# Fixed on-chip addresses, inputs of each stage loaded by the stage before, and four cache pages of a group taken a quarter of the sequence apart

## The diff under test

- Every SBUF tensor gets a fixed address. A new class `Handed` holds the tensors and semaphores that one stage fills and the next one reads.
- The last part of each stage issues the first loads of the next: q, k, v and the linear branch's input of tiles 0 and 1 for the prompt's attention; own rows, constants, page numbers and the first four page groups for the samples; w_out and tiles 0 and 1 for the output projection; the first w_gate and w_up tile; the first half of w_down.
- In the projection the whole raw chunk of w_in is held, and lo is written over it; likewise for w_out. The loads at the program's start are in another order.
- The first `gate_up_lo` is computed by VectorE.
- A page group is pages g, g+8, g+16, g+24 of a sample (before: 4g to 4g+3). The four pages' windowed sums then go to the four 32-partition quarters of `cmp_ps`, one after the other.

```diff
+def place(nc, name, at, shape, dtype=F32):
+    with ExitStack() as below:
+        if at > SBUF_FROM:
+            below.enter_context(nc.sbuf_tensor(f"below_{name}", [P, (at - SBUF_FROM) // 4], F32))
+        return below.enter_context(nc.sbuf_tensor(name, shape, dtype))
+class Area:
+    def __init__(self, nc, at, end=SBUF_TO):
+        self.nc, self.at, self.end = nc, at, end
+    def sb(self, name, shape, dtype=F32):
+        words = 1
+        for n in shape[1:]:
+            words *= n
+        made = place(self.nc, name, self.at, shape, dtype)
+        self.at += -(-words * 4 // 64) * 64
+        assert self.at <= self.end, (name, self.at, self.end)
+        return made
+KEPT_AT = 17088
+TABLES_AT = 22208
+WORK_AT = 30720
+RING_AT = 116992
+UPPER_AT = 149760
+OWN_AT = 213248
+NORMED_AT = 17088
+HIDDEN_AT = 86720
+UP_AT = 182528
+UP_RAW_AT = 221120
...
-        w_raw = [sb(f"w_in_raw{n}", [P, 2, BANK]) for n in range(2)]
-        w_hi = [sb(f"w_in_hi{n}", [P, KT, BANK], F32R) for n in range(2)]
-        w_lo = [sb(f"w_in_lo{n}", [P, KT, BANK], F32R) for n in range(2)]
+        w_hi_1 = sb("w_in_hi1", [P, KT, BANK], F32R)
+        w_raw_1 = sb("w_in_raw1", [P, KT, BANK])
+        w_lo_1 = place(nc, "w_in_lo1", WORK_AT + 2 * KT * TOKENS * 4 + KT * BANK * 4, [P, KT, BANK], F32R)
...
+        w_raw_0 = sb("w_in_raw0", [P, KT, BANK])
+        w_lo_0 = place(nc, "w_in_lo0", UPPER_AT, [P, KT, BANK], F32R)
+        w_hi_0 = sb("w_in_hi0", [P, KT, BANK], F32R)
+        w_raw, w_hi, w_lo = [w_raw_0, w_raw_1], [w_hi_0, w_hi_1], [w_lo_0, w_lo_1]
...
             def load_w(c, pair):
-                load = c * (KT // 2) + pair
-                if load >= 2:
-                    sp.wait_ge(w_lo_ready, 2 * load - 2)
+                if c >= 2 and pair == 0:
+                    ring.wait_filled(sp, "main", (c - 1) * TILES - 1)
                 to = 0
                 for at, cols in CHUNKS[c]:
-                    sp.dma_start(w_raw[load % 2][:, :, to:to + cols],
+                    sp.dma_start(w_raw[c % 2][:, 2 * pair:2 * pair + 2, to:to + cols],
                                  a["w_in"][0, 2 * pair * P:(2 * pair + 2) * P, at:at + cols].rearrange(
-                                     "(k p) n -> p k n", p=P)).then_inc(w_landed[pair], 16)
+                                     "(k p) n -> p k n", p=P)).then_inc(w_landed[c % 2][pair], 16)
                     to += cols
...
+            def hand_over(i):
+                n = i % 2
+                ring.wait_filled(sp, "main", GLA_G * TILES - 1)
+                sp.wait_ge(q2_stored[n], 16 * PROMPT_TILES // 2)
+                for place_ in range(2):
+                    sp.wait_ge(k2_stored[place_], 16 * PROMPT_TILES)
+                sp.wait_ge(log_a_stored[n], 16 * PROMPT_TILES // 2)
+                for place_ in range(Y_PLACES):
+                    sp.wait_ge(y_stored[place_], 16 * sum(stores_of(m) for m in range(
+                        place_, GLA_G * TILES + i + 1, Y_PLACES)))
+                handed.load_attention(sp, scratch[:4], i)
+                handed.load_gla(sp, scratch[:4], i)
...
             load_x(1)
             load_w(0, 2)
             load_w(0, 3)
+            load_x(2)
+            load_w(1, 0)
             sp.dma_start(q_gain[:, :, :], a["q_norm"].rearrange("l (a d) -> l a d", a=1).to_broadcast(
                 [P, HEADS, HD])).then_inc(consts_landed, 16)
             sp.dma_start(k_gain[:, :, :], a["k_norm"].to_broadcast([P, 3, HD])).then_inc(consts_landed, 16)
             sp.dma_start(gla_gain[:, :], a["gla_norm"].to_broadcast([P, DV])).then_inc(consts_landed, 16)
             sp.dma_start(w_a2[:, :], a["w_a2"][0]).then_inc(consts_landed, 16)
             sp.dma_start(b_a[:, :], a["b_a"]).then_inc(consts_landed, 16)
-            load_w(1, 0)
-            load_w(1, 1)
             sp.wait_ge(cleared, 1)
             for which in range(2):
                 for j in range(P // CMP_BLOCK):
                     sp.dma_start(cmp_w[j * CMP_BLOCK:(j + 1) * CMP_BLOCK, which, j:j + 1],
                                  a["cmp_pos_w"][0, which].rearrange("(c a) -> c a", a=1),
                                  allow_slow_non_contiguous=True).then_inc(consts_landed, 16)
+            for pair in range(1, KT // 2):
+                load_w(1, pair)
             for m, (c, i) in enumerate(STEPS):
-                if c == 0 and i + 2 < TILES:
+                if c == 0 and 1 <= i and i + 2 < TILES:
                     load_x(i + 2)
-                if i in (2, 4) and c + 1 < len(CHUNKS):
-                    load_w(c + 1, i // 2 + 1)
-                if i in (6, 8) and c + 2 < len(CHUNKS):
-                    load_w(c + 2, i // 2 - 3)
+                if c and i < KT // 2 and c + 1 < len(CHUNKS):
+                    load_w(c + 1, i)
                 if m >= 2:
                     if STEPS[m - 2][0] in (GLA_QK, GLA_V) or STEPS[m - 2][1] == PROMPT_TILES:
                         store(m - 2)
...
                     store_k2(m - 3)
                 if m >= 5 and z_of(m - 5):
                     store_log_a(STEPS[m - 5][1])
+                if m - 3 >= GLA_G * TILES and m - 3 < GLA_G * TILES + 2:
+                    hand_over(m - 3 - GLA_G * TILES)
...
+class Handed:
+    def __init__(self, nc, sem):
+        for_attention = Area(nc, UPPER_AT, OWN_AT)
+        self.q2 = [for_attention.sb(f"q2_in{n}", [P, HEADS, P], F32R) for n in range(2)]
+        self.k_all = [for_attention.sb(name, [P, KV_HEADS, 2, SEQ], F32R) for name in ("k_slc", "k_win")]
+        self.v_all = for_attention.sb("v_all", [P, PROMPT_TILES, 2, KV_HEADS * HD])
+        self.gla_in = [for_attention.sb(f"gla_in{n}", [P, GLA_COLS]) for n in range(2)]
...
+        for_samples = Area(nc, OWN_AT)
+        self.own_rows = for_samples.sb("sample_rows_sb", [SAMPLE_ROWS, SAMPLE_COLS])
+        self.page_numbers = for_samples.sb("page_numbers", [1, DEC_BATCH * N_PAGES], I32)
+        self.sample_consts = for_samples.sb("sample_consts_sb", [P, CONST_COLS])
+        self.rest_at = for_samples.at
+        self.page = place(nc, "pages", RING_AT, [P, PAGE_PLACES * PAGE_GROUP, 4 * KV_HEADS * HD])
...
+        self.w_out_raw = place(nc, "w_out_raw", UPPER_AT, [P, KT, D_MODEL])
+        for_output = Area(nc, RING_AT, UPPER_AT)
+        self.mix_in = [for_output.sb(f"mix_in{n}", [P, D_MODEL]) for n in range(2)]
+        self.x_res = [for_output.sb(f"x_res{n}", [P, D_MODEL]) for n in range(2)]
...
+        self.up_raw = place(nc, "gate_up_raw", UP_RAW_AT, [P, 2, KT, P])
...
+        self.down_raw0 = place(nc, "down_raw0", UP_AT, [P, FT // 2, 2 * P])
...
+    def load_attention(self, sp, scratch, i):
+        q2_rows, k2_rows, v_rows, gla_in_rows = scratch
+        n = i % 2
+        sp.dma_start(self.q2[n][:, :, :].rearrange("p h t -> p (h t)").bitcast(F32), q2_rows[i]).then_inc(
+            self.q_landed[n], 16)
+        for branch in range(2):
+            sp.dma_start(self.k_all[branch][:, :, :, i * P:(i + 1) * P].bitcast(F32),
+                         k2_rows[i, :, branch, :].rearrange("p (v a t) -> p v a t", v=KV_HEADS, a=2)).then_inc(
+                             self.k_landed[n], 16)
+    def load_gla(self, sp, scratch, i):
+        q2_rows, k2_rows, v_rows, gla_in_rows = scratch
+        n = i % 2
+        sp.dma_start(self.gla_in[n][:, :], gla_in_rows[i]).then_inc(self.gla_landed[n], 16)
+        sp.dma_start(self.v_all[:, i, :, :], v_rows[i].rearrange("p (s c) -> p s c", s=2)).then_inc(
+            self.v_landed[n], 16)
+    def load_page_group(self, nc, sp, a, place_, n):
+        _, numbers = nc.values_load_multi_w_load_instructions(
+            self.page_numbers[0:1, bass.ds(n, PAGE_GROUP)], engines=(mybir.EngineType.SP,), min_val=0,
+            max_val=a["cache_nsa_kv"].shape[1] - 1)
+        for j, number in enumerate(numbers):
+            slot = place_ * PAGE_GROUP + j
+            sp.dma_start(self.page[:, slot, :], a["cache_nsa_kv"][0, bass.ds(number, 1)].rearrange(
+                "a p s h d -> (a p) (s h d)")).then_inc(self.page_landed[slot], 16)
+    def load_samples(self, nc, sp, a, sample_rows):
+        for b in range(DEC_BATCH):
+            sp.dma_start(self.page_numbers[:, b * N_PAGES:(b + 1) * N_PAGES].rearrange("a (g j) -> a g j",
+                                                                                      j=PAGE_GROUP),
+                         a["page_table"][b:b + 1, :].rearrange("a (j g) -> a g j", j=PAGE_GROUP),
+                         allow_slow_non_contiguous=True).then_inc(self.pages_landed, 16)
+        sp.dma_start(self.own_rows[:, :], sample_rows[:, :]).then_inc(self.own_landed, 16)
+        sp.dma_start(self.sample_consts[:, :], a["sample_consts"]).then_inc(self.consts_landed, 16)
+    def load_mix(self, sp, mix_T_rows, i):
+        sp.dma_start(self.mix_in[i % 2][:, :], mix_T_rows[i]).then_inc(self.mix_landed[i % 2], 16)
+    def load_x(self, sp, x_rows, i):
```

(137 more changed lines are left out.)

224 lines of the change are left out of this document (96 added, 128 removed).

## The computation

```python
def trunk_layer(x, q_pos, past_kv, win_buf, gla_s0, ln_mix, w_in, ...):
    h = rms_norm(x, ln_mix)
    q, kv, gate, gq, gk, gv, gg, ga = jnp.split(h @ w_in, SPLIT_POINTS, axis=-1)
    ...
    o_c, p_c = compressed_branch(q, q_pos, full[:, :, 0], full[:, :, 1], cmp_pos_w, slopes)
    idx = select_blocks(p_c, q_pos, L)
    o_s = selected_branch(q, q_pos, idx, full[:, :, 2], full[:, :, 3], slopes)
    ...
    x = x + jnp.concatenate([o_nsa.astype(x.dtype), o_g], axis=-1) @ w_out
    h2 = rms_norm(x, ln_ffn)
    x = x + (jax.nn.silu(h2 @ w_gate) * (h2 @ w_up)) @ w_down
    return x, new_rows, new_win, s_new

def compressed_branch(q, q_pos, k_c, v_c, w_pos, slopes):
    ...
    kc = jnp.einsum('bnckd,c->bnkd', kb, w_pos[0])   # 32 rows of the cache weighted into one block
    vc = jnp.einsum('bnckd,c->bnkd', vb, w_pos[1])
```

## Baseline

| what | value |
|---|---|
| median of three runs | 2070.01 us (2068.39 to 2070.65) |
| the profiled execution | 2080.76 us, its span 2079.0 us |
| TensorE matmul busy (PE) | 1879.6 us, 90% of the span |
| VectorE, ScalarE, GpSimd busy | 988.9, 635.8, 461.9 us |
| DMA | 199.78 MB, mean 96 GB/s |
| PE idle ahead of `up_bank` (L2782), released by GpSimd `gate_up_lo` | 15.2 us, once |
| PE idle ahead of `down_bank` (L2969), released by GpSimd `normed_lo` | 12.8 us, once |
| one `gate_up_lo` on GpSimd (L2815) | 4616 ns |
| issue to landing, median: `gate_up_raw` of w_gate, w_up; `down_raw`; `w_in_raw` | 4.0, 5.2; 6.2; 4.0 us |
| 700 to 750 us | PE busy 19.56 us, granted clock 0.65 |
| 800 to 1040 us | PE busy 231.29 us, granted clock 1.00, DMA share 0.71 |
| 1040 to 1140 us | PE busy 58.27 us, granted clock 0.66 |

### Its profile

How to read it: one execution, slowest core, us unless ns; L and a number is a source line. 1 busy time by engine, 2 the same in 40 slices (tenths; PEclk the granted TensorE clock), 3 DMA queues, 4 the chain that set the end, 5 groups by cost and what they waited for, 6 DMA issues and landing times. The chain is left out here.

```text
span 2079.0 us, 32719 instructions
## 1 busy us (share of the span) xinstructions
PE 1879.6 (90%) x12023; PEld 1657.6 (80%) x12023; DVE 988.9 (48%) x1933; ACT 635.8 (31%) x1373; POOL 461.9 (22%) x439
## 2 busy tenths in 40 slices
PE   4999997799999579999856959999999999799998
PEld 3878785688888446777635849999999999799998
DVE  3745115678888224344313543444454444443443
ACT  3424221566666221232212111111111110344543
POOL 1422103211111321222100102121111210344543
PEclk8999998899999889999957989999999999899999
DMA  4334321321110467877416312112111110221220
GB/s 130 129 120 134 96 64 44 132 92 62 52 52 11 142 235 233 287 258 236 149 29 163 122 53 61 40 40 56 45 40 40 40 52 9 93 80 51 79 71 21
DMA packets 157994, 199.78 MB, mean 96 GB/s; under 512 B 15602, under 2 KB 103812, under 8 KB 157764
## 3 DMA queue, kind: packets, MB, share of 16 engines
q1 hardware_dynamic: 146260, 178.82, 27.8%
q10 hardware_dynamic: 8736, 10.55, 1.5%
q0 software_dynamic: 2896, 9.05, 1.1%
HBM read 163.25 MB, written 39.27 MB: 97 GB/s over the span
## 5 line engine op out<-in xcount | busy, mean ns | idle before, releaser
L2782 PE MATMUL up_bank<-normed_lo,gate_up_hi 128*128 128x384 f32 (+1 forms) x1056 | 345.4, 327 | 15.2 <-POOL gate_up_lo L2815 15.2
L2784 PE MATMUL up_bank<-normed_hi,gate_up_lo 128*128 128x384 f32 (+1 forms) x1056 | 345.3, 327 | 0.0
L2783 PE MATMUL up_bank<-normed_hi,gate_up_hi 128*128 128x384 f32 (+1 forms) x1056 | 345.2, 327 | 0.0
L2782 PEld LDWEIGHTS up_bank<-normed_lo,gate_up_hi 128*128 128x128 f32 x1056 | 199.2, 189 | 15.3 <-POOL gate_up_lo L2815 15.3
L2783 PEld LDWEIGHTS up_bank<-normed_hi,gate_up_hi 128*128 128x128 f32 x1056 | 199.1, 189 | 0.0
L2784 PEld LDWEIGHTS up_bank<-normed_hi,gate_up_lo 128*128 128x128 f32 x1056 | 199.1, 189 | 0.0
L2815 POOL TENSOR_TENSOR gate_up_lo<-gate_up_raw,gate_up_hi 128x2048 fp32r<-128x2048 f32 x22 | 101.6, 4616 | 400.1 <-ACT gate_up_hi L2791 400.1
L2988 DVE TENSOR_TENSOR normed_lo<-hidden,normed_hi 128x1088 fp32r<-128x1088 f32 x89 | 116.1, 1310 | 156.0 <-ACT normed_hi L2922 156.0
L2969 PE MATMUL down_bank<-normed_lo,normed_hi 128*128 128x384 f32 x528 | 174.0, 330 | 13.1 <-POOL normed_lo L2954 12.8
L2954 POOL TENSOR_TENSOR normed_lo<-down_raw,normed_hi 128x256 fp32r<-128x256 f32 x88 | 135.0, 1538 | 189.0 <-ACT normed_hi L2930 189.0
L2971 PE MATMUL down_bank<-normed_hi,normed_lo 128*128 128x384 f32 x528 | 174.9, 331 | 0.0
(11 more groups left out here) (354 smaller groups left out, 3470.0 us busy)
## 6 DMA issues: line engine op xcount, KB each, us to landing
pages<-in_cache_nsa_kv SPq DMA_DIRECT2D x256, 256.0 KB, 4.1
gate_up_raw<-in_w_gate SPq DMA_DIRECT2D x22, 512.0 KB, 4.0
gate_up_raw<-in_w_up SPq DMA_DIRECT2D x22, 512.0 KB, 5.2
down_raw<-in_w_down SPq DMA_DIRECT2D x8, 1408.0 KB, 6.2
w_in_raw<-in_w_in SPq DMA_DIRECT2D x20, 512.0 KB, 4.0
gla_in<-gla_in_rows SPq DMA_DIRECT2D x8, 896.0 KB, 4.7
gla_in_rows<-y SPq DMA_DIRECT2D x24, 256.0 KB, 2.0
x_in<-in_x_prompt SPq DMA_DIRECT2D x8, 512.0 KB, 3.8
```

Source lines behind the costliest of these rows:

```text
L2782: nc.tensor.matmul(out, w_hi, x_lo, start=(k == 0), stop=False)
L2783: nc.tensor.matmul(out, w_hi, x_hi, start=False, stop=False)
L2784: last = nc.tensor.matmul(out, w_lo, x_hi, start=False, stop=(k == KT - 1))
```

## Forecast, written ahead of the run

TensorE, busy 90% of the span, was taken to bound the kernel. Terms of -15, -9, -16, -24, -8, -6 and -4 us summed to -82, page order counted as nothing: 1988 us, 8 in 10 between 1935 and 2010.

## On the chip

Run time went down by 4.2%.

The kernel after takes 1986.53 us (median of four runs, 1983.37 to 1990.32) against 2070.33 us (2068.39 to 2076.75): ratio 0.9576, 95% interval 0.9546 to 0.9607, or 84 us less. The forecast was 1988.

The account below looks back on a forecast made before the run.

Parts of the forecast that it names:

- "I count nothing" for the page order: Samples' stage, 976 window products at 122 ns: neighbours in different columns don't overlap, so pages a quarter apart gain nothing.
- The prediction's reserve: Samples' stage: if four quarters overlap, up to half of 119 us goes, perhaps 45 net, time 1943; 3 in 10.
- the DMA engines, at a share of 0.71: Samples' stage: this DMA share would cut the gain from overlapping quarters to perhaps 45 us net.
- The sum of the loads, -82: Whole kernel: all counted terms, loads taken out of TensorE's waits between stages plus the clock, -82 us.
- feed-forward up -8: Start of up, 15.2 us wait: load of about 5 goes, first lo moves from GpSimd to VectorE, -8 us.
- down -6: Start of down, 12.8 us wait: a landing of 6.2 us goes, -6 us.
- prompt's attention -9: Start of prompt's attention, 19.4 us wait: the load goes; drain, stores and barrier stay, -9 us.
- output projection -24: Start of output projection, 22.9 us for first w_out_lo and some 7 after: raw weights ready, split remains, -24 us.
- The start, -15: Kernel start, 17.6 us wait for x_in: third tile's load moves ahead of eight cmp_w loads issued over 13.33 us, about -15.
- The samples, -16: Start of samples' stage, waits of 12.4 us for own rows and 10.2 for pages: both loaded before, -16 us.
- The clock, -4: Around the stage changes: shorter idle gives back some of the time at the low clock, -4 us.
- The way to a slower kernel: Projection: late w_in chunk loads; if each of four chunk changes stopped TensorE 25 us, time 2088 us; slower 0.03.

## Looking back

### Why the prediction was right, and which of its steps were wrong

The time was right, 1988 forecast and 1986.5 measured, but two of its steps were wrong by about the same amount in opposite directions: 32 us too much for the loads, 38 us too little for the page order. That the sum came out within 2 us is luck.

**The main cause of the gain.** Two parts, told apart by runs. Inputs loaded one stage ahead, and the smaller moves with them (no run splits these), bring 50 us: with the old page order alone put back the kernel took 2024.7 us, 0.9757 of before (0.9720 to 0.9794). The page order brings the other 38: it sends the four pages' window products to four different quarters of the columns, where they run side by side, and the 1,024 instructions keep TensorE busy for 43.9 us instead of 127.6. Alone, in the kernel before, it gave 0.9847 (0.9811 to 0.9883).

**"I count nothing" for the page order: wrong.** It came from products that alternate between two halves of the columns: 50.4 us for 468, 108 ns each, hardly better than the 122 ns of the window products, so I took them for not overlapping. The division was the mistake. These products come in bursts of 2 to 16, some at half clock and some broken up by longer products, and each burst ends with the 270 ns of its last one. One full burst at full clock, from the timeline of the kernel before:

```profile
1073.51 1.09 PE L1931 MATMUL slc_out<-values,sample_probs_T 128*64 128x128 f32 x16 [0.85 <-DVE sample_probs_T L2098]
```

16 in 1.09 us, against 16 in 1.93 for the products of one quarter. The halves did overlap, and the trace before showed it. Without the last one's 0.27 us that is 55 ns each, half of 110; four quarters give (0.64 - 0.27)/15 = 25 ns, about a quarter. The prediction's reserve, that up to half of the 119 us goes and about 45 net remain, was the better reading: 84 us of products went, 38 net.

**Where the other half of the products' time stayed.** In the profile the samples' stage lost 70 us of TensorE's busy time through the page order and became 38 us shorter. The other matmuls of the stage took 15 us more, while the granted clock of the stage fell from 0.93 to 0.87 (less of the time at 2.4 GHz and more at 1.2, with TensorE pausing more often before), and TensorE stood idle for 32 us more, with 26 us of waits for pages from 735 to 1000 us. Both are against the kernel with the old page order alone put back. I had expected the DMA engines, at a share of 0.71, to be that limit. They weren't: with three quarters of the page bytes the waits stayed at 26.0 us. The sync engine was: reading four page numbers and issuing four loads takes its queue 3.7 us a group, and with the table reads left out the waits fell to 3.6 us and the time to 1970.5; in the old page order the same edit gained nothing (2027.1 against 2024.7 us). Only 16 of the 22.8 us of waits became time.

**The sum of the loads, -82: too large, 50 measured.** What was right in it is the mechanism, load by load. The sizes, forecast and measured by the wait in the two traces (the falls named here add up to 47 us, near the 50 of the run): feed-forward up -8 and -8.0 (15.2 to 7.2); down -6 and -4.2 (12.8 to 8.6); prompt's attention -9 and -5.9 (19.4 to 13.5), with the drain of the last SiLU, its store and the barrier left; output projection -24 and -17.5 (30.0 us in four waits to 12.5 in one), since the split of the first weights still starts only behind the barrier. Two terms missed by more. The start, -15: the wait went from 17.6 to 13.7 us. The third tile of x did come early, and then the fourth stood behind the same constants; I had followed the queue for one tile only. The cause was wrong too: the prediction took the 13.33 us over which the eight small cmp_w loads were issued for their own cost, but in the kernel after they were issued within 3.56 us and TensorE still waited. With the fourth tile moved ahead of the cmp_w loads too, the wait was 8.2 us, its load still 17.2 us under way. By the packets it is mostly the load of q_gain, 1,024 packets of 256 bytes from 15 to 29 us, that fills this time; no run left it out. The samples, -16: own rows 12.4 to 6.1 as meant, but of the wait for pages 10.2 us only 1.1 went. Four groups lay ready, and new loads started only when GpSimd, behind 10 us of clearing and tables, had copied the first. With the copies moved ahead of that, the wait fell to 2.8 us, but it ended at 730.6 us instead of 731.4, since TensorE was held until 709.4 us by ScalarE in both: no gain clear of noise (0.9558 against 0.9576).

**The clock, -4: small either way.** The output projection's stretch rose from 0.87 to 0.92, but that of the prompt's attention fell from 0.96 to 0.94 with 5.6 us more of busy time, which is why that stage became only 2.4 us shorter behind a wait that lost 6.3 us at its end.

**The way to a slower kernel** (a raw chunk of w_in loaded only once the one two before it is used up) did not come about: the projection stage became 13 us shorter, and TensorE shows no wait for the rests of w_in, where before it had 2.0 us of them.

### What to carry to other kernels

Before an overlap is ruled out, read one burst in the timeline at a known clock: busy time divided by count mixes pace, tails and clock. Give small products that follow each other different column quarters where the output allows it; in the groups of 16 here the order inside didn't matter. When TensorE gets faster in a stage fed by indexed loads, count the instructions of the issuing engine per load too, and follow a prefetch to the last engine that holds the stage's start, since a wait for another engine can take back what the prefetch gains. When a load is late, look at which packets the DMA engines move in that time before blaming the loads next to it in the queue.

### What the runs showed of the hardware

- Same-quarter products of 128 columns in float32 start 110 ns apart at full clock; those of four quarters start in waves of four within 20 to 40 ns, in both orders of the program that were run.
- The sync engine needs 3.7 us for a group of four loads with addresses from a table, and about 2.1 us for four with computed addresses; 256 KB or 192 KB each made no difference to the pace.
- A 512 KB load issued at 16.1 us took 17.2 us to land while the DMA engines moved under 60 GB/s from 15 to 30 us; the median of such loads is 5.5 us. Meanwhile the 256 KB of q_gain, one row of 256 bytes written 1,024 times, moved in 1,024 packets over about 14 us.
